# A decoder layer on eight cores: both tiles of x are loaded and normalised ahead of the weights, and the first down product moves between the plain ones

### What is the reference?

```python
# D_MODEL 1024, D_FF 2816, x: (2, 8192, 1024) float32
x = x + 0.5 * swiglu(rms_norm(x, ffn1_norm), w_gate1, w_up1, w_down1)
h = rms_norm(x, mix_norm)
z = h @ w_in                      # q, k, v, u, gate_b, gate_c
attn = sliding_window_sink_attention(q, k, v, sinks, rel_bias_table)
conv = gate_b * causal_short_conv(gate_c * u, conv_w)
x = x + concat(rms_norm(attn), rms_norm(conv)) @ w_out
x = x + 0.5 * swiglu(rms_norm(x, ffn2_norm), w_gate2, w_up2, w_down2)
return rms_norm(x, final_norm)

def swiglu(h, w_gate, w_up, w_down):
    return (silu(h @ w_gate) * (h @ w_up)) @ w_down
```

### What was edited?

The loads of both tiles of x come first, with the gains ahead of them on ScalarE's queue; the first weight load waits for the sixth of the eight pieces of x, the halo rows wait for the second weight, and identity, attention gain, sinks and halo flag follow them on SyncE's queue. Bias and mask wait for TensorE to reach the point of the program at which their loads are written. Both tiles are squared, summed and normalised before any plain product. The halo's normalisation moves one plain product up, and its first gate/up product goes between the last two plain ones. In the FFNs without a halo the first down product (`first_prod`) goes between the two plain products of the last group; its copy into the next bank is issued before the squares that follow, and the squares after the plain rows are held back.

```diff
-            def row(o, t):
+            def row(o, t, now_=True):
...
-                if c < 6 or t == 0:
+                if now_ and (c < 6 or t == 0):
                     sq_step(1)
...
                 plain_t(0, *get(0), 0)
-                lead_mid(0)
                 plain_t(0, *get(0), 1)
+                lead_mid()
                 plain_t(1, *get(1), 0)
-                lead_mid(1)
+                halo_gu(0, *get(0))
+                fin_pair(0)
                 plain_t(1, *get(1), 1)
-                for j in range(nlead):
-                    halo_gu(j, *get(j))
-                    fin_pair(j)
                 bg.extend(h_sums()[3:4])
                 ahead(nlead)
+                halo_gu(1, *get(1))
+                fin_pair(1)
...
-            def plain_jg(k, t, jg):
+            def plain_jg(k, t, jg, mid=None):
...
                     if jg == 2:
                         xadd(b, o, t)
-                        row(o, t)
+                        row(o, t, k > 0)
+                    if mid is not None and o == 3:
+                        mid()
                 tick()
...
-            def dprod(dp, P, start):
+            def dprod(dp, P, start, then=None):
...
                 tick()
+                if then is not None:
+                    then()
                 sq_step(3)
                 drain(2)
...
+            def first_prod(dp):
+                b0 = 3 * (dp % 2)
+                dprod(dp, 1, True, lambda: put(ps[b0 + 1], PB(b0 + 1), ps[b0], PB(b0)))
...
             for jg in range(3):
-                plain_jg(0, 0, jg)
+                plain_jg(0, 0, jg, (lambda: first_prod(0)) if jg == 2 and not has_halo else None)
...
-            def first_prod(dp):
-                b0 = 3 * (dp % 2)
-                dprod(dp, 1, True)
-                put(ps[b0 + 1], PB(b0 + 1), ps[b0], PB(b0))
-            first_prod(0)
+            if has_halo:
+                first_prod(0)
...
-        for i in range(4):
-            toks.append(load(x0[:, 0, 2 * i:2 * i + 2, :].rearrange("p a b -> p (a b)"), x_d[0, 0][:, i * 1024:(i + 1) * 1024], xsem[i],
-                             x0.k(0, slice(2 * i, 2 * i + 2)), "sp" if i % 2 == 0 else "act"))
         load(gains[:, 0:NGCOL], gains_d, su["gains"], gains.k(), "act")
-        load(identf[:], ident_d, su["ident"], identf.k(), "act")
-        load(gattn[:], gattn_d, su["gattn"], gattn.k(), "act")
-        load(esink[:, :, 0], sinks_d, su["sinks"], esink.k(), "act")
-        load(halo[:, 0:1], halo_d, su["halo"], halo.k(), "act")
+        for t in range(2):
+            for i in range(4):
+                toks.append(load(x0[:, t, 2 * i:2 * i + 2, :].rearrange("p a b -> p (a b)"), x_d[0, t][:, i * 1024:(i + 1) * 1024],
+                                 xsem[4 * t + i], x0.k(t, slice(2 * i, 2 * i + 2)), "act" if t == 0 and i % 2 == 1 else "sp"))
...
-        for i in range(4):
-            toks.append(load(x0[:, 1, 2 * i:2 * i + 2, :].rearrange("p a b -> p (a b)"), x_d[0, 1][:, i * 1024:(i + 1) * 1024], xsem[4 + i],
-                             x0.k(1, slice(2 * i, 2 * i + 2)), "sp"))
-        toks.append(load(xh[:].rearrange("p a b -> p (a b)"), xh_d, su["xh"], xh.k(), "sp"))
-        for n in range(2, NSLOT):
-            gates[n] = [toks[6]]
+        gates[0] = [toks[5]]
         w_issue()
+        load(xh[:].rearrange("p a b -> p (a b)"), xh_d, su["xh"], xh.k(), "sp", [(wsem[1]["sem"], 16, None)])
+        load(identf[:], ident_d, su["ident"], identf.k(), "sp")
+        load(gattn[:], gattn_d, su["gattn"], gattn.k(), "sp")
+        load(esink[:, :, 0], sinks_d, su["sinks"], esink.k(), "sp")
+        load(halo[:, 0:1], halo_d, su["halo"], halo.k(), "sp")
 
         def load_bias(st):
             eb, mk = MX[st]["eb"], MX[st]["mk"]
-            load(eb[:].rearrange("p a b -> p (a b)"), bias_d, bsem[0], eb.k(), "sp")
-            load(mk[:].rearrange("p a b -> p (a b)"), mask_d, bsem[1], mk.k(), "sp")
+            at = [(S.engs["pe"]["sem"], S.engs["pe"]["count"], "pe")]
+            load(eb[:].rearrange("p a b -> p (a b)"), bias_d, bsem[0], eb.k(), "sp", at)
+            load(mk[:].rearrange("p a b -> p (a b)"), mask_d, bsem[1], mk.k(), "sp", at)
...
-        def norm_full(x, t, gcol, b):
+        def norm_full(x, t, b, step=8):
+            for k0 in range(0, 8, step):
+                for kc in range(k0, k0 + step):
+                    sq_row(x, kc, t)
+                norm_mm(t, b, range(k0, k0 + step))
+            r = next_rs()
+            rstd_of(b, width(t), 1.0 / D, r)
+            return r
+
+        for t in range(2):
+            r = norm_full(x0, t, 6 + t, 2)
             for kc in range(8):
-                sq_row(x, kc, t)
-            return norm_stats(t, b)
-
-        r0 = norm_full(x0, 0, G_FFN1, 6)
-        for kc in range(8):
-            h_mul(x0, kc, 0, G_FFN1, r0)
-
-        def lead_mid_first(part):
-            if part == 0:
-                r1 = norm_full(x0, 1, G_FFN1, 7)
-                for kc in range(8):
-                    later(("h", 1), lambda kc=kc: h_mul(x0, kc, 1, G_FFN1, r1))
-                bg.extend(h_sums()[:3])
-            else:
-                rh = norm_full(None, "h", G_FFN1, 6)
-                for kc in range(8):
-                    later(("h", "h"), lambda kc=kc: h_mul(None, kc, "h", G_FFN1, rh))
-                setup2()
+                h_mul(x0, kc, t, G_FFN1, r)
+        bg.extend(h_sums()[:3])
+
+        def lead_mid_first():
+            rh = norm_full(None, "h", 6)
+            for kc in range(8):
+                later(("h", "h"), lambda kc=kc: h_mul(None, kc, "h", G_FFN1, rh))
+            setup2()
```

More of the change, by code:

```diff
@@ L746, in ffn @@
             if kind == "plain":
-                pass
                 plain_t(0, *get(0), 0)
-                pass
-                lead_mid(0)
-                pass
                 plain_t(0, *get(0), 1)
+                lead_mid()
                 plain_t(1, *get(1), 0)
-                lead_mid(1)
+                halo_gu(0, *get(0))
+                fin_pair(0)
                 plain_t(1, *get(1), 1)
-                for j in range(nlead):
-                    halo_gu(j, *get(j))
-                    fin_pair(j)
                 bg.extend(h_sums()[3:4])
                 ahead(nlead)
+                halo_gu(1, *get(1))
+                fin_pair(1)
             else:
@@ L1313, in build_program @@
         S.op("act", lambda e: e.activation(out=sm[0][:, 8:9], in_=epst[:, 0:1], func=AF.Ln), reads=[epst.k()], writes=[sm[0].k()])
[L1315 to L1321, removed]
-        for i in range(4):
-            toks.append(load(x0[:, 1, 2 * i:2 * i + 2, :].rearrange("p a b -> p (a b)"), x_d[0, 1][:, i * 1024:(i + 1) * 1024], xsem[4 + i],
-                             x0.k(1, slice(2 * i, 2 * i + 2)), "sp"))
-        toks.append(load(xh[:].rearrange("p a b -> p (a b)"), xh_d, su["xh"], xh.k(), "sp"))
-        for n in range(2, NSLOT):
-            gates[n] = [toks[6]]
-        w_issue()
+        gates[0] = [toks[5]]
+        w_issue()
+        load(xh[:].rearrange("p a b -> p (a b)"), xh_d, su["xh"], xh.k(), "sp", [(wsem[1]["sem"], 16, None)])
[3 more added lines that the diff above has]
+        load(halo[:, 0:1], halo_d, su["halo"], halo.k(), "sp")
         def load_bias(st):
             eb, mk = MX[st]["eb"], MX[st]["mk"]
-            load(eb[:].rearrange("p a b -> p (a b)"), bias_d, bsem[0], eb.k(), "sp")
-            load(mk[:].rearrange("p a b -> p (a b)"), mask_d, bsem[1], mk.k(), "sp")
+            at = [(S.engs["pe"]["sem"], S.engs["pe"]["count"], "pe")]
+            load(eb[:].rearrange("p a b -> p (a b)"), bias_d, bsem[0], eb.k(), "sp", at)
+            load(mk[:].rearrange("p a b -> p (a b)"), mask_d, bsem[1], mk.k(), "sp", at)
         def bias_parts(st):
```

### What does the profiler show before the change?

One profiled execution on the slowest core, in us unless ns is written; L12 is line 12 of the kernel. 1 busy time (PEld: TensorE's weight loads), 2 busy tenths in 40 slices (PEclk: granted clock), 3 DMA queues, 4 the chain that ended last, 5 costly groups with the idle time before them and its releaser, 6 DMA issues.

```text
span 1260.5 us, 18312 instructions; the slowest of 8 cores (1250.6 to 1260.5 us)
## 1 busy us (share of the span) xinstructions
PE 1151.2 (91%) x6012; PEld 529.6 (42%) x6012; DVE 736.9 (58%) x1359; ACT 484.3 (38%) x829; POOL 98.6 (8%) x182
## 2 busy tenths in 40 slices
PE   2679999999989889999997999989999898999895
PEld 0245554554444334444442444434444443444342
DVE  1346666646234677667574778764534567775844
ACT  2334443122434355454414454311334444455112
POOL 1000100101000001101010101100100000010010
PEclk9799999999999999999998999989999999999998
DMA  9434344357512228556244466653921133544453
GB/s 239 89 60 74 68 82 79 61 78 125 93 18 34 34 51 207 97 99 104 48 78 86 86 148 119 149 119 62 171 49 33 18 51 68 100 82 83 76 92 134
DMA packets 36859, 111.63 MB, mean 89 GB/s; under 512 B 3616, under 2 KB 13984, under 8 KB 36000
## 3 DMA queue, kind: packets, MB, share of 16 engines
q0 software_dynamic: 31584, 88.62, 41.7%
q1 hardware_dynamic: 4176, 20.45, 4.6%
q10 hardware_dynamic: 1008, 1.41, 0.4%
HBM read 190.67 MB, written 8.39 MB: 158 GB/s over the span
## 4 chain that ended last, share of the span: by engine, by line
PE 79%; DVE 7%; DMA 4%; issue 4%; ACT 4%; DVEq 0%; ACTq 0%; POOL 0%; POOLq 0%
PE psall L584 37%; PE psall L852 15%; PE psall L983 9%; PE psall L1254 4%; PE psall L817 3%; PE psall L596 2%; PE psall L549 2%; DMA gains_sb<-gains 2%; PE psall L707 2%; DMA w_sb<-wm 1%; DVE hq_sb L483 1%; DMA w_sb<-wf 1%; DVE w_sb L380 1%; PE psall L1138 1%; PE psall L871 1%
## 5 line engine op out<-in xcount | busy, mean ns | idle before, releaser
L584 PE MATMUL psall<-hq_sb,w_sb 128*128 128x512 bf16 x1344 | 309.7, 381 | 10.5 <-DMA w_sb<-wf 3.1
L584 PE MATMUL psall<-ht_sb,w_sb 128*128 128x512 bf16 x1008 | 234.1, 381 | 17.1 <-DVE w_sb L380 10.1
L584 PEld LDWEIGHTS psall<-hq_sb,w_sb 128*128 128x128 bf16 x1344 | 130.2, 98 | 175.9 <-issue 27.3
L380 DVE TENSOR_TENSOR w_sb<-w_sb 128x512 bf16<-128x512 bf16 (+1 forms) x480 | 185.6, 414 | 23.0 <-DVE w_sb L380 1.8
L515 DVE TENSOR_TENSOR u_sb<-psall,u_sb 128x512 f32<-128x512 f32 x168 | 115.8, 690 | 120.9 <-ACT u_sb L512 103.9
L363 POOL DMA_DIRECT2D w_sb<-wf x148 | 82.8, 560 | 1010.1 <-DVE a_sb L526 327.6
L542 ACT ACTIVATE sq_sb<-x_sb 128x512 bf16<-128x512 f32 x112 | 68.2, 627 | 239.6 <-DVE x_sb L718 187.4
L584 PEld LDWEIGHTS psall<-ht_sb,w_sb 128*128 128x128 bf16 x1008 | 96.4, 98 | 140.6 <-issue 31.9
L512 ACT ACTIVATE u_sb<-psall 128x512 f32<-128x512 f32 x168 | 100.3, 597 | 136.3 <-PE psall L584 115.4
L852 PE MATMUL psall<-a_sb,w_sb 128*128 128x512 bf16 x528 | 126.1, 386 | 9.1 <-ACT psall L512 9.1
L983 PE MATMUL psall<-hq_sb,w_sb 128*128 128x512 bf16 x544 | 126.1, 386 | 6.6 <-DMA w_sb<-wm 3.9
(11 more groups left out here) (100 smaller groups left out, 878.6 us busy)
## 6 DMA issues: line engine op xcount, KB each, us to landing
w_sb<-wf POOLq DMA_DIRECT2D x128, 512.0 KB, 6.8
w_sb<-wm POOLq DMA_DIRECT2D x16, 768.0 KB, 15.5
outT<-x_sb SPq DMA_DIRECT2D x16, 512.0 KB, 3.7
w_sb<-wf POOLq DMA_DIRECT2D x20, 384.0 KB, 7.9
x_sb<-xs SPq DMA_DIRECT2D x2, 2048.0 KB, 20.1
x_sb<-xs SPq DMA_DIRECT2D x6, 512.0 KB, 20.6
eb_sb<-biasT SPq DMA_DIRECT2D x2, 1024.0 KB, 20.4
mk_sb<-maskT SPq DMA_DIRECT2D x2, 1024.0 KB, 22.7
```

Source lines behind the costliest of these rows:

```text
L380: S.op("dve", lambda e: e.tensor_tensor(out=w[:, o, 0:c], in0=w[:, i0, 0:c], in1=w[:, i1, 0:c], op=op), reads=[w.k(i0, slice(0, c)), w.k(i ...
L584: inst = e.matmul(ps[b], lhsT=w[:, wi, c * 128:(c + 1) * 128], rhs=h_op(which, c)[0], start=(start and c == 0), stop=(c == 3), skip_group_ ...
```

### What were the times without the change?

| | before |
|---|---|
| time, median of 3 (us) | 1259.88 (1256.9 to 1383.44) |
| profiled execution: time / span of its slowest core (us) | 1262.13 / 1260.5 |
| spans of the eight cores (us) | 1250.6 to 1260.5 |
| TensorE busy | 1151.2 us, 91% |
| VectorE / ScalarE busy | 736.9 us, 58% / 484.3 us, 38% |
| chain that ended last: PE / DVE / DMA / issue / ACT | 79% / 7% / 4% / 4% / 4% |
| TensorE busy from 0 to 30 / 30 to 52 / 52 to 100 / 100 to 250 us | 7.24 / 12.17 / 39.11 / 150.00 us |
| DMA rate from 0 to 30 us | 237 GB/s, engines busy 92% |

### What did the forecast say?

The prediction took TensorE as bound by waiting in the opening 80 us and busy throughout from 100 to 250 us. It summed 1260 - 18 (opening) - 6 (down products) = 1236 us, range 1226 to 1248.

### Did it help?

Run time went down by 2.7%.

The kernel got faster: the ratio of the times is 0.9726, 95% interval 0.9698 to 0.9754, so some 34.5 us less than the 1258.3 us that the kernel before took beside it on average. The forecast was 1236 us, 1226 to 1248.

The account below looks back on a forecast made before the run.

Parts of the forecast that it names:

- The opening: Up to 80 us TensorE is bound by waiting; 13, 2 and 3 us go, 18 us in front, all on the chain.
- the gap of 13 us: Opening: TensorE nearly idle from 36.2 to 51.11 us; the second normalisation ahead of the plain products removes 13 us.
- x lands near 20 us: Opening: x near 20 us, both statistics by 23 us, the first two weights near 24 us.
- plain products start 2 us sooner: Opening: plain products run from near 24 us without the gap; the earlier start saves 2 us.
- The halo's new place and earlier weight sums: Opening: first halo product between plain ones hides part of a 3.7 us wait; with earlier weight sums, 3 us.
- The down products: After the first down product TensorE waits 9.1 us in three places; the change removes about 6 us.
- Of 9.1 us of waits for ScalarE's copy, 6 go: Down products: six matmuls between, and the copy ahead of the squares, remove about 6 us of the 9.1.
- the cost that the forecast feared from weights wanted sooner: Down products: the down weights are wanted 1.3 us sooner, which may cost some of the 6 us back.
- Waits are all that a wait costs: Down products: the forecast counted about 6 us from 9.1 us of waits and named no slower matmuls behind them.
- The way to a slower kernel that the forecast named: Opening: gate near 27 us, plain products near 41 us; with late down weights 1264 us; slower by over 2% 0.02.

### Why was the prediction right in its mechanism and too small in its size?

The main cause of the 34.5 us is that TensorE's waits in two places went away, and with each the slower matmuls behind it: 22.3 us in the opening, up to the first down product, and 11.2 us in the three down products without a halo (that part put alone into the kernel before gave 0.9911). The forecast had both places, and 18 and 6 us for them.

**The opening: 18 us forecast, 22.3 measured.**

- *The second normalisation goes ahead of the plain products and the gap of 13 us disappears.* Right, and the largest piece: 56 plain matmuls now run from 28.81 us without a break. It was not run by itself. As a remainder it is 10.7 us of the opening's 22.3, less 6.2 for the loads and 5.4 for the halo; by the whole kernel's time, 34.5 less 11.2, 5.4 and 5.4, it is 12.5 us.
- *x lands near 20 us because weights, bias and mask stay out of its way, and plain products start 2 us sooner.* The first half is right as far as it was seen (the second tile's squares ran from 19.79 us without a wait), the second wrong: over the cores plain products began at 24.75 us in place of 25.15 (medians), and on the slowest core the ninth matmul then waited 1.56 us for its weight, whose load had waited for x. The loads matter elsewhere. Put alone into the kernel before they gave nothing (1.0014); taken out of the whole change they cost 5.4 us, and the opening ended 6.2 us later. They pay only once the second tile is squared ahead of the plain products, since then its arrival starts them.
- *The halo's new place and earlier weight sums bring 3 us.* Too small: with the halo put back the opening ended 5.4 us later. Of the 3.7 us of waits in the halo's products 2.3 us stayed after the change. What came back with the old place were 1.33 us for its product on VectorE and 4.50 us for weight sums, in place of 2.4 us. The matmuls behind the 4.50 us were not priced: 15 took 4.91 us there, where 16 take 3.62 us elsewhere.
- *Not in the forecast:* the first tile's plain products were slow as well. In the kernel before 28 of them took 8.02 us, 286 ns each, and after the change 56 took 12.25 us, 219 ns each; for 28 that is 1.9 us, an estimate from these two rows. The weight loads, one for each matmul, come some 0.43 us apart in the kernel before, and 0.2 us apart only from 31.96 us (first line); after the change they do so from 25.79 us (second line):

```profile
31.96 3.77 PEld L596 LDWEIGHTS psall<-hq_sb,w_sb 128*128 128x128 bf16 x18 [0.24 <-issue]
...
25.79 0.96 PEld L596 LDWEIGHTS psall<-hq_sb,w_sb 128*128 128x128 bf16 x5 [0.21 <-issue]
```

**The down products: 6 us forecast, 11.2 measured.** This is the term most mis-sized, and it failed in two steps.

- *Of 9.1 us of waits for ScalarE's copy, 6 go.* The copy's wait went entirely, and what is left is 2.1 us, 1.7 for additions and 0.4 for a weight (the cost that the forecast feared from weights wanted sooner): 7 us of waits removed. The forecast did not read why the copy was late. At the longest of the three waits it was ready to go at about 820.9 us and ran at 824.81, because ScalarE takes its program in order and two squares ahead of the copy waited for VectorE. With the copy put ahead of these squares and the product left in place, the wait for it fell to 2.6 us over three places, and not quite half of the gain was had (0.9961, some 5 us); the rest needs the move.
- *Waits are all that a wait costs.* This is the larger miss: the three down products shortened by 11.5 us where 7 us of waits went. Without the other 4 us the time would have been near 1228 us and inside the range of 1226 to 1248.

The second step is seen in the kernel before. TensorE's weight loads around the end of the slow stretch behind the opening's gap (start, length, idle before):

```profile
54.91 0.15 PEld L596 LDWEIGHTS psall<-hq_sb,w_sb 128*128 128x128 bf16 x1 [0.28 <-issue]
55.33 0.15 PEld L596 LDWEIGHTS psall<-hq_sb,w_sb 128*128 128x128 bf16 x1 [0.28 <-issue]
55.76 10.27 PEld L596 LDWEIGHTS psall<-hq_sb,w_sb 128*128 128x128 bf16 x48 [0.28 <-issue]
```

They come 0.42 us apart until 55.76 us and 0.214 us apart (10.27/48) from there: TensorE had come back at 51.11 us, at half speed. Granted clock in the stretch from 34 to 52 us (busy time of PE, PEld, DVE, ACT, POOL, then PEclk, DMA share, GB/s), first the kernel before:

```profile
34.00:52.00 18.00, 8.17 (x26) 2.61 (x25) 6.08 (x9) 7.29 (x12) 0.00 (x0) 0.73 0.67 120
```

then the kernel before with TensorE's waits filled by small matmuls on ones:

```profile
34.00:52.00 18.00, 16.35 (x195) 12.09 (x194) 6.08 (x9) 8.47 (x13) 0.00 (x0) 1.00 0.64 121
```

and the kernel after:

```profile
34.00:52.00 18.00, 14.99 (x81) 6.95 (x80) 7.91 (x15) 7.16 (x16) 0.00 (x0) 1.00 0.52 112
```

TensorE ran at the lower of its two levels, 1.2 GHz, for a part of the stretch before, after standing idle; filled or without the gap it was granted 2.4 GHz throughout. The Trainium skill (TensorE: Matmul & The Clock Gate, Part 1) says that the clock has these two levels and falls when the engine has been idle; the spacing of 0.42 and 0.214 us here agrees. The same is seen in the down products: right behind the wait of 4.61 us in the kernel before the granted clock was 0.50, and in the same down product after the change it was 1.00 throughout.

```profile
825.50:830.60 5.10, 5.07 (x12) 1.81 (x13) 2.95 (x3) 0.00 (x0) 0.00 (x0) 0.50 0.99 223
...
781.69:855.20 73.51, 71.97 (x334) 32.41 (x332) 46.38 (x80) 13.73 (x21) 8.05 (x14) 1.00 0.62 119
```

The small matmuls do none of the work that TensorE waits for, and still took 6.9 us off the whole kernel (0.9945), 3.3 us in the opening and 4.0 us in the down products; and 7 us of waits with these 4 us make the 11 us that the down part is worth.

The way to a slower kernel that the forecast named, a late gate that puts the plain products at 41 us, did not come: with almost nothing but x on the queues the weight loads were issued at 17.75 us, not 27. The 1264 us that the forecast gives for it are not added up there.

### What carries over to other kernels?

Price a wait of TensorE by its length and by the matmuls behind it, read from their spacing in the trace and on more than one core. When an engine waits for a small copy on an engine that is mostly idle, look at what stands ahead of the copy in that engine's program: here two squares that waited for a third engine. And loads brought forward pay only if the work that uses them stands first in the program as well: the same loads were worth nothing in the old order and 5 us in the new.

### What did the runs show of the hardware that was not expected?

Matmuls on ones whose result nobody reads kept the granted clock at 1.00 through a gap of some 13 us and made the kernel 6.9 us faster, though they do no work for it. In the down products of the kernel before, the fill took 2.4 us off the one with a wait of 4.61 us (8 matmuls in 3.57 us behind it, where 8 took 1.89 us elsewhere), 1.7 us off the one with a wait of 3.65 us (medians), and nothing off the one with a wait of 0.82 us (76.25 us against 76.26).

The same wait did not cost the same on every core. All eight cores waited 3.65 to 3.87 us in the last of these down products, without the fill; on cores 4 and 7 it took 75.63 us, as long as with the fill, and on the other six 77.31 to 78.21 us. The matmuls behind the wait, first on the slowest core, then on core 4:

```profile
1184.36 2.37 PE L852 MATMUL psall<-a_sb,w_sb 128*128 128x512 bf16 x8 [3.65 <-ACT psall L512]
...
1175.83 1.89 PE L852 MATMUL psall<-a_sb,w_sb 128*128 128x512 bf16 x8 [3.65 <-ACT psall L512]
```

and the granted clock there, in the same order:

```profile
1184.30:1190.00 5.70, 5.64 (x19) 2.29 (x20) 4.01 (x5) 0.24 (x1) 0.00 (x0) 0.70 0.01 3
...
1175.80:1181.50 5.70, 5.61 (x26) 2.61 (x28) 5.54 (x6) 0.63 (x1) 0.00 (x0) 1.00 0.09 15
```

So with wait and program the same, the core whose granted clock stayed at 1.00 was 1.7 us shorter in this part than the slowest core.
